# The attention-times-gate product of the merge moved from VectorE to GpSimd, with two buffers

### What does this kernel compute?

```python
o_attn, attn_state = attn_fn(qa, ka, va)
q, k, v, log_f = hgrn_gates(hq, hf, hi, lb)
o_hg, hg_state = hgrn_fn(q, k, v, log_f)
o_hg = rms_norm(o_hg.reshape(B, T, HG_VWIDTH), norm_g_l).astype(x.dtype) * jax.nn.silu(hg)
merged = jax.nn.sigmoid(ga) * o_attn + jax.nn.sigmoid(gb) * o_hg
x = layer_norm(DEEPNORM_ALPHA * x + merged @ w_out_l, ln1_g_l, ln1_b_l)
ffn_out, conv_state = conv_ffn(x, conv_buf, w_up_l, conv_w_l, conv_b_l, w_down_l)
x = layer_norm(DEEPNORM_ALPHA * x + ffn_out, ln2_g_l, ln2_b_l)
```

### Which lines change?

GpSimd makes `om` times `TA` into one of two buffers, taken in turn by merges; the second lies in columns 5120 to 7167 of `xe`. VectorE keeps the scaling of `x1` and the sum. GpSimd waits for the `ga` gates, the attention output, the sum that last read the buffer, and, for the buffer in `xe`, the last attention of the stage.

```diff
-            o1 = rg[:, 2048:3072]
+            o1 = [rg[:, 2048:3072], xe[:, 5120:7168].bitcast(F32)]
...
                 if kind == "mrg":
                     j = s[1]
-                    x1, om = late("x1", st, j), late("om", st, j)
+                    x1 = late("x1", st, j)
                     for half in range(2):
-                        dve.wait_ge(*G["gate_a"].at(st, "ga", half, j))
                         dve.wait_ge(*G["gate_v"].at(st, "gb", half, j))
                     if st == 0:
                         dve.wait_ge(*G["bring"].at(j))
-                    else:
-                        dve.wait_ge(*G["av"].at(st, j, 3))
-                    if XTN[st, j] > 0:
-                        dve.wait_ge(*G["mrg"].at(*XT[XTN[st, j] - 1]))
-                    dve.tensor_tensor(out=o1, in0=om, in1=late("TA", st, j), op=ALU.mult)
                     dve.wait_ge(*G["rsd"].at(st, j))
                     dve.scalar_tensor_tensor(out=x1, in0=x1, scalar=rsd[j][:], in1=late("G", st, j), op0=ALU.mult, op1=ALU.mult).then_inc(*G["mrg2"].up(st, j))
                     dve.wait_ge(*G["mrg2"].at(st, j))
+                    dve.wait_ge(*G["mrg1"].at(st, j))
                     if XTN[st, j] > 1:
                         dve.wait_ge(*G["tr_m"].at(*XT[XTN[st, j] - 2]))
-                    dve.tensor_tensor(out=mb[XTN[st, j] % 2][:], in0=x1, in1=o1, op=ALU.add).then_inc(*G["mrg"].up(st, j))
+                    dve.tensor_tensor(out=mb[XTN[st, j] % 2][:], in0=x1, in1=o1[XTN[st, j] % 2], op=ALU.add).then_inc(*G["mrg"].up(st, j))
...
+                elif kind == "mrg":
+                    j = s[1]
+                    for half in range(2):
+                        pool.wait_ge(*G["gate_a"].at(st, "ga", half, j))
+                    if st == 0:
+                        pool.wait_ge(*G["bring"].at(j))
+                    else:
+                        pool.wait_ge(*G["av"].at(st, j, 3))
+                    if XTN[st, j] > 1:
+                        pool.wait_ge(*G["mrg"].at(*XT[XTN[st, j] - 2]))
+                    if XTN[st, j] % 2:
+                        pool.wait_ge(*G["av"].at(HOST[j] if st == 0 else st, 3, 3))
+                    pool.tensor_tensor(out=o1[XTN[st, j] % 2], in0=late("om", st, j), in1=late("TA", st, j), op=ALU.mult).then_inc(*G["mrg1"].up(st, j))
```

### What did one profiled run look like?

The page is one execution under the profiler, slowest core; times in us unless marked ns, Lnnn a source line. Parts: engine busy times, 40 slices in busy tenths (PEclk is TensorE's granted clock), DMA queues, the critical chain, the costliest instruction groups (busy, mean ns, idle before and its releaser), DMA issues.

```text
span 1536.2 us, 27614 instructions; the slowest of 8 cores (1508.0 to 1536.2 us)
## 1 busy us (share of the span) xinstructions
PE 1293.4 (84%) x8716; PEld 642.5 (42%) x8716; DVE 962.9 (63%) x1926; ACT 735.4 (48%) x1334; POOL 232.1 (15%) x266
## 2 busy tenths in 40 slices
PE   3656587899799999988788999987999997976996
PEld 2433343344344444444344444443555443433442
DVE  1542354566756567658589577767686675776745
ACT  2453244674355444743555446733665434734530
POOL 1130011212000022140233121210000220210001
PEclk9887688899999999999999999999999998998998
DMA  9899863678578999345587545333333329332442
GB/s 169 161 213 150 176 154 135 110 173 211 156 189 196 209 210 251 124 165 165 165 259 233 180 165 158 114 121 133 128 122 141 142 102 209 111 138 96 165 140 108
DMA packets 67519, 247.57 MB, mean 161 GB/s; under 512 B 10242, under 2 KB 31874, under 8 KB 44882
## 3 DMA queue, kind: packets, MB, share of 16 engines
q1 hardware_dynamic: 54706, 201.92, 40.3%
q0 software_dynamic: 12672, 43.88, 19.5%
HBM read 237.34 MB, written 61.50 MB: 195 GB/s over the span
## 4 chain that ended last, share of the span: by engine, by line
PE 56%; DVE 15%; DMA 9%; issue 9%; ACT 6%; SPq 2%; POOL 1%; DVEq 1%; ACTq 0%; POOLq 0%
PE pb L631 28%; PE pb L638 15%; PE pb L957 6%; DMA sb_wbuf<-W 4%; SPq L1687 2%; DMA ss_xmT<-xmT 2%; DVE sb_stat L1235 2%; DMA Wb<-sb_wbuf 1%; PE pb L648 1%; DMA sb_wbuf<-Wb 1%; DVE sb_xe L1335 1%; DVE sp_gt L1297 1%; DVE sp_x L1242 1%; PE pb L675 1%; DVE sb_S L1373 1%
## 5 line engine op out<-in xcount | busy, mean ns | idle before, releaser
L631 PE MATMUL pb<-sp_ke,sb_wbuf 128*128 128x512 bf16 x1408 | 320.4, 382 | 3.3 <-ACT sp_ke L1177 1.4
L631 PEld LDWEIGHTS pb<-sp_ke,sb_wbuf 128*128 128x128 bf16 x1408 | 134.3, 98 | 154.5 <-issue 9.2
L638 PE MATMUL pb<-sb_wbuf,sp_xTb 128*128 128x512 bf16 (+1 forms) x576 | 139.3, 391 | 12.6 <-DVE sp_bufA L1430 6.5
L638 PE MATMUL pb<-sb_wbuf,sb_xTb 128*128 128x512 bf16 (+1 forms) x576 | 130.8, 377 | 0.0
L631 PE MATMUL pb<-sb_xTb,sb_wbuf 128*128 128x512 bf16 x416 | 111.7, 426 | 17.3 <-ACT sp_gt L985 5.6
L1197 ACT ACTIVATE sp_rg<-pb 128x512 f32<-128x512 f32 x88 | 52.6, 598 | 135.2 <-PE pb L631 130.2
L1335 DVE TENSOR_TENSOR sb_xe<-sb_xe,sb_masks 128x512 bf16<-128x512 bf16 x136 | 67.0, 510 | 72.3 <-ACT sb_xe L1103 69.9
L1072 ACT ACTIVATE sb_tg<-pb 128x512 f32<-128x512 f32 x108 | 64.2, 594 | 97.9 <-PE pb L638 87.3
L957 PE MATMUL pb<-sb_wbuf,sb_xe 128*128 128x512 bf16 x448 | 103.9, 391 | 7.4 <-DMA sb_wbuf<-W 5.2
L638 PE MATMUL pb<-sb_wbuf,sp_kb 128*128 128x512 bf16 x352 | 88.5, 398 | 15.5 <-ACT sp_kb L1158 11.1
L631 PE MATMUL pb<-sp_xTb,sb_wbuf 128*128 128x512 bf16 x416 | 94.0, 379 | 3.3 <-ACT sb_tg L1072 1.5
(11 more groups left out here) (271 smaller groups left out, 2209.9 us busy)
## 6 DMA issues: line engine op xcount, KB each, us to landing
sb_wbuf<-Wb SPq DMA_DIRECT2D x116, 1024.0 KB, 5.4
sb_wbuf<-W POOLq DMA_DIRECT2D x29, 1024.0 KB, 13.3
Wb<-sb_wbuf SPq DMA_DIRECT2D x29, 1024.0 KB, 12.0
sb_xe<-xtok SPq DMA_DIRECT2D x34, 256.0 KB, 5.1
y<-sp_x SPq DMA_DIRECT2D x16, 512.0 KB, 3.2
Wb<-W POOLq DMA_DIRECT2D x5, 1024.0 KB, 27.6
sp_bufA<-s SPq DMA_DIRECT2D x10, 512.0 KB, 5.6
hs<-sp_bufA SPq DMA_DIRECT2D x10, 512.0 KB, 4.9
```

The source lines that it names most:

```text
L631: ins = pe.matmul(pb[b][:, 0:n], lhsT=w[:, k, c4 * 128:(c4 + 1) * 128], rhs=rhs(k), start=(k == 0), stop=(k == 7))
L638: ins = pe.matmul(pb[b][0:m, a:512], lhsT=lhs(k), rhs=w[:, k, a:512], start=(k == 0), stop=(k == 7))
```

### How fast was the old version?

| | |
|---|---|
| median of 3 runs | 1527.62 us (1526.69 to 1529.45) |
| profiled execution | 1537.26 us |
| its span, slowest core (core 7) | 1536.2 us |
| spans of the 8 cores | 1508.0 to 1536.2 us |
| PE busy | 1293.4 us (84%) |
| DVE (VectorE) busy | 962.9 us (63%) |
| ACT (ScalarE) busy | 735.4 us (48%) |
| POOL (GpSimd) busy | 232.1 us (15%) |
| chain that ended last | PE 56%; DVE 15%; DMA 9%; issue 9%; ACT 6% |

### What was expected?

VectorE was taken to decide when merged rows are ready at the end of each stage's gates. About 4.5 us gained, perhaps 0.5 us returned: 1527.6 - 4.1 = 1523.5 us, between 1518.5 and 1528.5 us.

### What happened to the run time?

Change in run time: +0.98%.

The changed kernel took 1543.24 us (median of 4 runs, 1538.26 to 1546.6), the kernel before 1528.53 us beside it: a ratio of 1.0098, with a 95% interval of 1.006 to 1.0136, so about 15 us slower (9 to 21). The forecast was 1523.5 us, faster. Some executions of a kernel are longer, with the cores of one die at a lower granted clock, and such runs (here one of the four before, 1644.58 us) are counted in the medians but not in the ratios.

What follows compares the result with a forecast made beforehand.

Steps and rivals of the forecast that it cites:

- What bounds the merges: At the end of each stage's gates, VectorE decides when merged rows are ready, while TensorE mostly has work.
- The product's cost on GpSimd: Per merge, a GpSimd product of 1024 elements per partition takes 2.5 us, estimated from 1.27 us for 512.
- the products would be ready in time: Last stage: GpSimd's last gate product at 1356.8 us, VectorE's first merge near 1360 us; two buffers should suffice.
- contention at "perhaps 0.5 us": In the exposed merges, some overlap of VectorE sums with GpSimd instructions returns perhaps 0.5 us of the gain.
- The way to the other side: All 18 products stretch VectorE by 0.65 us or delay sums: 12 us, about 1535 us; chance of slower 0.10.
- The gain, 4.5 us: Two merges before the waiting transpose, in the sample-state and last stages: up to 2.4 us each, about 4.5 together.
- The sum itself: The forecast's closing arithmetic for the whole kernel: nearly 4 us left, 1527.6 - 4.1 = 1523.5 us.

### Why was the prediction wrong?

The main cause: while GpSimd reads SBUF for its product (about 2.5 us), VectorE instructions with two operands in SBUF stand still, and the products lie beside the gates, scalings and sums that pace the merges. (A gate is VectorE's last step on half of a row's gates; a scaling and a sum are its two steps of a merge.) Taking 1.22 us off VectorE per merge put up to 1.9 us of standing still on it, 1.5 us in the mean of the 18 products (VectorE was busy 969.3 us, and 942.4 us with the product replaced by fills). With fills that kept GpSimd as busy but read nothing, the kernel took 1514.2 us; with the product, 1543.2 us.

- **What bounds the merges.** The prediction said that VectorE decides when merged rows are ready. That held. On the slowest core VectorE was busy 63.2 of the 74.0 us between the first and the last merge transposes of the four stages.
- **The product's cost on GpSimd.** It was estimated at 2.5 us and took about 2.5 us.
- **That the products would be ready in time.** They were: in the last stage the first ended at 1360.85 us, before the first sum could start, and nowhere does the profile show a sum that waited for a product. It did not matter.
- **The failed step: contention at "perhaps 0.5 us".** The prediction took it to fall only now and then into the merges that TensorE waits for, and sized it from one sum that took 1.88 us instead of 1.23 us beside a GpSimd instruction, called rare because 17 of 18 sums showed nothing. But before the change GpSimd was busy only 0.49 us in all four merge stretches, so there had been almost nothing to meet. Afterwards it was busy 30.2 us there, scalings took up to 3.15 us instead of 1.28 us, and TensorE's wait for merged rows went from 6.3 to 12.4 us. A GpSimd product that nobody waited for, added to the kernel before, cost 24 us by itself (1557.7 against 1533.4 us).
- **The way to the other side.** The prediction's own counter-case, that all 18 products stretch VectorE's work, named the right mechanism and got a tenth of the chance. It priced each meeting at 0.65 us, 12 us together, and so came to 1535 us, 8 us short. A meeting measured up to 1.9 us (3.13 against 1.27 us), since the instruction waits for the rest of the product.
- **The gain, 4.5 us.** This was too small as well. With the product cut to 32 columns, its result left out of the sum and all waits kept, the kernel took 1516.8 us against 1533.4 us, 16.6 us less. The 2 x 1.22 us per stage counted only what TensorE was seen to wait for at the transposes in two stages. The merge stretches shrank in all four, by 15.2 us together, and the granted clock rose in them from 0.85 to 0.91 up to 1.00. TensorE's busy time for the same matmuls fell there from 55.2 to 47.9 us, so 7.3 us of the 15.2 came with the clock, and 7.9 us from stops of all kinds that went (18.8 to 10.9 us). The clock figures allow that: 19.9 x 0.09 + 16.2 x 0.11 + 22.8 x 0.15 + 15.1 x 0.11 = 8.7 us is the most that the slower clock could have cost before. Both kernels that showed the gain leave the product out of the merged rows, so their values differ; whether the values touch the clock was not tried. But the right values do not rule out the high clock: in the kernel before, three of the eight cores ran the first merge stretch at 1.00.
- **The sum itself.** Twice 2.44 us is 4.9 and not 4.5 us, and 4.5 less 0.5 is 4.0 and not 4.1 us. Neither slip matters here.

In the sum: free of contention the move is worth about -16.6 us, as far as kernels without the product can show it. With it the kernel was 14.7 us slower than the kernel before (1543.24 against 1528.53 us). So the standing still takes about 31 us back when each kernel is compared with the runs beside it, and 26 us by the two times themselves (1543.2 and 1516.8 us), since the kernel before took 5 us less beside the changed kernel than beside the other. In the merge stretches of the slowest cores it is 25.7 us (84.5 against 58.8 us).

The traces of all eight cores say the same. The four merge stretches, in the mean of the cores, took 71.8 us before (69.5 to 74.3), 82.6 us after (80.9 to 83.7), 56.8 us with the product cut to 32 columns, 56.4 us with fills, 92.5 us with the product nobody waits for, and 71.2 us with the second buffer alone. The rest of the span was 1446 to 1455 us in all six. So what the change did lies in the merges: 10.8 us, inside the interval of 9 to 21 us. Outside them single cores lie far apart in one execution (1436 to 1465 us before), for instance by a wait for a weight load near 180 us, ahead of any merge: over 13 us on one core before and on three after, but also on three in each of the two faster kernels, so it does not make the difference between those and the changed one. Whether it has a part in the loss against the kernel before stays open, with one trace of each.

The Trainium skill, "SBUF — State Buffer", section "Who interferes with whom", says that a VectorE instruction with two SBUF inputs contends with a GpSimd instruction that reads SBUF, and not with one that only writes it. The runs here agree: 3.13 us for a scaling beside the product, 1.28 us beside the fills. The same page of the Trainium skill, section "SBUF: two separate sides", says that the one that starts first has the port that both use for its whole instruction, and that the other blocks fully. The products here agree: each held gate ended 0.55 us, and each held scaling or sum 1.08 us, behind the product. The one stretched sum of the kernel before does not: beside a GpSimd instruction with a single input (3.82 us from 695.58 us) it took 1.88 us and ended 0.66 us before it, and so on each of the eight cores (0.65 us), so that instruction did not hold it to its end. What sets the two apart was not tested.

### What carries over to other kernels?

Before work moves from VectorE to GpSimd, list the VectorE instructions that will run beside it, and count their SBUF operands. Where they have two and the moved work reads two, charge up to the GpSimd instruction's whole duration to VectorE; here a product of 2.5 us cost VectorE 1.5 us in the mean and relieved it of 1.22 us. That a trace shows almost no stretching says little until one has looked at how long GpSimd was busy in that stretch. And a stretch where TensorE keeps stopping for another engine can be worth more than its listed waits, in both directions: here 15.2 us against the 4.5 us that the waits had given, 7.3 us of it by the granted clock.

### What did the runs show of the hardware?

- A GpSimd fill of 128x1024 f32 took 0.95 us (three in a row 3.10 us), and left two-input VectorE instructions beside it at their usual 0.69, 1.28 and 1.22 us.
- VectorE instructions with one operand in PSUM and one in SBUF were not held up by a product: eight of them beside one took 0.33 us each, on every core.
- It goes both ways: a product that started at 1371.91 us, just behind the start of a scaling, took 2.96 us instead of 2.57 us.
- The granted clock followed the stops in the merges. On the slowest core it was 1.00 in all four stretches with the product cut away (TensorE busy 47.9 of 58.8 us). In the last stretch after the change it was 0.62 on average: TensorE had stopped for 3.79 us for the first merged row until 1366.07 us, and from 1366.5 to 1380.2 us the clock was at 0.50, the level of 1.2 GHz.
